# Output projection of the two later mixers computed from split operands

### What is the reference?

```python
def token_mixer(h, w_in, ..., w_out, cos, sin):
    proj = h @ w_in
    ...
    return jnp.concatenate([o_nsa, o_fox, o_moba], axis=-1) @ w_out

for l in range(DEPTH_2):
    ...                                   # feed-forward 1
    h = ada_norm(x, norm_g[l, 1], ...)
    x = x + mod[:, 1, 2][:, None, :] * token_mixer(h, w_in[l], ..., w_out[l], cos, sin)
    ...                                   # feed-forward 2
```

### What was edited?

The weights and the attention output are split for the projection, and each of its 32 products becomes three of fp32r. ScalarE copies the weights' high parts in eight pieces of 128x1024 in the steps 4, 6, 8, 10 and 12 to 15 of the attention loop, behind what it does in that step already. VectorE subtracts the low parts in the same steps and writes them over the weights; each subtraction waits for the copy of the same piece. ScalarE still copies the finished pairs, now as fp32r, and VectorE subtracts their low parts. The projection goes through token half 0 and then 1, as before.

```diff
-        o2, pt = places(6144, 2048, 4 * 384)
+        pt, = places(8192, 4 * 384)
+        o_hi, o_lo = split[:, 4096:6144], split[:, 6144:8192]
+        out_lo = [(ring_split[:, (G_LAYER + PER_LAYER * l + FC) % 2], ring_down_split[:]) for l in range(LAYERS)]
+        out_hi = [split[:, 0:4096], split[:, 12288:16384]]
...
+        OUT_BESIDE = {4: 0, 6: 1, 8: 2, 10: 3, 12: 4, 13: 5, 14: 6, 15: 7}
...
+            def out_products(l, t, h, k):
+
+                if t == 0:
+                    pe.wait_ge(w_low, low_at(l, PIECES2 + 4 * h + k // 2))
+                    if h == 0:
+                        pe.wait_ge(o_ready, 8 * l + k + 1)
+                a, w = slice(k * S + t * P, k * S + (t + 1) * P), slice(k * 512, (k + 1) * 512)
+                mm(bank[2 * t + h], o_hi[:, a], out_hi[h][:, w], start=(k == 0), stop=False, skip_group_check=True)
+                mm(bank[2 * t + h], o_hi[:, a], out_lo[l][h][:, w], start=False, stop=False, skip_group_check=True)
+                return mm(bank[2 * t + h], o_lo[:, a], out_hi[h][:, w], start=False, stop=(k == KD - 1), skip_group_check=True)
+
+            def project_split(l, n, begun):
+
+                for t in range(NT):
+                    for h in range(2):
+                        for k in range(begun if t == 0 and h == 0 else 0, KD):
+                            last = out_products(l, t, h, k)
+                        last.then_inc(bank_full, 1)
+                        if t == 1 and h == 0:
+                            transposes(n, 0)
...
-                        project_start(g + 6, lhs, 2 * l + 3, (0,), o_ready, 8 * l)
+                        out_products(l, 0, 0, 0)
...
-                project(g + 6, lhs, 2 * l + 3, o_ready, 8 * l, n + 1, 4)
+                project_split(l, n + 1, 4)
...
+                def high_out(u):                                   # ScalarE
+
+                    if u == 0:
+                        act.wait_ge(slot_full[g % 2], full_count(g + 6))
+                    if u == 4:
+                        act.wait_ge(side_loaded, 16 * (2 * l + 3))
+                    src = (ring[:, g % 2], side)[u // 4]
+                    c = slice(u % 4 * 1024, u % 4 * 1024 + 1024)
+                    f(out_hi[u // 4][:, c], src[:, c], ACT.Copy).then_inc(w_high, 1)
...
                     for pair, p in LAST_OF_PAIR.items():
                         if p + 5 == i:
                             act.wait_ge(pv_full, U + p + 1)
-                            f(o2[:, pair * S:(pair + 1) * S], bank[O_BANK[pair % 2]][:, 0:S], ACT.Copy).then_inc(o_ready, 1)
+                            f(o_hi[:, pair * S:(pair + 1) * S], bank[O_BANK[pair % 2]][:, 0:S], ACT.Copy).then_inc(o_high, 1)
+                    if i in OUT_BESIDE:
+                        high_out(OUT_BESIDE[i])
...
-                for i in range(4, NP + 3):
-                    turned(i - 3)
+                def low_out(u):                                    # VectorE
+
+                    src = (ring[:, first % 2], side)[u // 4]
+                    c = slice(u % 4 * 1024, u % 4 * 1024 + 1024)
+                    dve.wait_ge(w_high, low_at(l, PIECES2 + u))
+                    tt(out_lo[l][u // 4][:, c], src[:, c], out_hi[u // 4][:, c].bitcast(F32), ALU.subtract).then_inc(w_low, 1)
+
+                for i in range(4, NP + 5):
+                    if i < NP + 3:
+                        turned(i - 3)
                     if i < NP:
                         maxima(i)
                     if i < NP + 1:
                         scales(i - 1)
+                    for pair, p in LAST_OF_PAIR.items():
+                        if p + 5 == i:
+                            c = slice(pair * S, (pair + 1) * S)
+                            dve.wait_ge(o_high, 8 * l + pair + 1)
+                            tt(o_lo[:, c], bank[O_BANK[pair % 2]][:, 0:S], o_hi[:, c].bitcast(F32), ALU.subtract).then_inc(o_ready, 1)
+                    if i in OUT_BESIDE:
+                        low_out(OUT_BESIDE[i])
```

More of the change, by code:

```diff
@@ L292, in build @@
         hT = sb("hT", [P, KD, S])
+        with nc.sbuf_tensor("ring_split", [P, 2, SLOT], F32R) as ring_split:
+            pass
         ring = sb("ring", [P, 2, SLOT])
+        with nc.sbuf_tensor("ring_down_split", [P, 4 * D], F32R) as ring_down_split:
+            pass
         ring_down = sb("ring_down", [P, 2, 2 * D])
@@ L563, in build @@
         pv_full = sem("pv_full")
+        o_high = sem("o_high")
         o_ready = sem("o_ready")
@@ L593, in build @@
         CM_G, CM_2 = len(T1), len(T1) + len(TG)
-        PIECES2 = 20
+        PIECES2, OUT_PIECES = 20, 8
+        OUT_BESIDE = {4: 0, 6: 1, 8: 2, 10: 3, 12: 4, 13: 5, 14: 6, 15: 7}
         def low_at(l, p):
-            return 37 + (PIECES2 + 1) * l + 2 + p
+            return 37 + (PIECES2 + OUT_PIECES + 1) * l + 2 + p
         DONE_MIX1, DONE_FFN1, DONE_A, DONE_MIX2, DONE_B, PER_LAYER_DONE = 0, 4, 7, 10, 14, 10
@@ L1006, in project @@
                         last.then_inc(bank_full, 1)
-                        if t == 1 and h == (n == 1):
+                        if t == 1 and h == 1:
                             transposes(n, 0)
@@ L1453, in mixer2 @@
                 pe.wait_ge(cm_evac, base + 16)
-                lhs = lambda k, t: o2[:, k * S + t * P:k * S + (t + 1) * P]
                 for i in range(3, NP + 4):
@@ L1457, in mixer2 @@
                         pe.wait_ge(s_max, U + NP)
-                        project_start(g + 6, lhs, 2 * l + 3, (0,), o_ready, 8 * l)
+                        out_products(l, 0, 0, 0)
                     if i == NP + 2:
-                        project_start(g + 6, lhs, 2 * l + 3, (1,), o_ready, 8 * l)
+                        out_products(l, 0, 0, 1)
                     if i == NP + 3:
-                        project_start(g + 6, lhs, 2 * l + 3, (2, 3), o_ready, 8 * l)
+                        out_products(l, 0, 0, 2)
+                        out_products(l, 0, 0, 3)
                     if i < NP + 3:
```

### What did one profiled run look like?

How to read it: one execution, slowest core, us unless ns; L and a number is a source line. 1 busy time by engine, 2 the same in 40 slices (tenths; PEclk the granted TensorE clock), 3 DMA queues, 4 the chain that set the end, 5 groups by cost and what they waited for, 6 DMA issues and landing times.

```text
span 1693.9 us, 31871 instructions
## 1 busy us (share of the span) xinstructions
PE 1619.6 (96%) x13130; PEld 1440.8 (85%) x13130; DVE 1087.4 (64%) x1763; ACT 674.7 (40%) x1003; POOL 228.9 (14%) x292
## 2 busy tenths in 40 slices
PE   3999988898999989999999999999999999999997
PEld 3998778785999989999896699999999888589997
DVE  5985455464677757787656467776878666454544
ACT  3443433402433353333446433335333355543333
POOL 0431345131300000000015000000000012300000
PEclk9999999999999999999999999999999999999999
DMA  9853110285778728876540488765787542154540
GB/s 390 345 226 125 50 52 4 70 296 203 287 289 325 313 81 327 311 301 244 211 166 2 160 325 326 293 265 218 294 331 286 229 189 95 55 224 162 210 160 39
DMA packets 49928, 359.15 MB, mean 212 GB/s; under 512 B 5536, under 2 KB 6304, under 8 KB 29856
## 3 DMA queue, kind: packets, MB, share of 16 engines
q1 hardware_dynamic: 49824, 357.68, 55.1%
HBM read 356.61 MB, written 1.05 MB: 211 GB/s over the span
## 4 chain that ended last, share of the span: by engine, by line
PE 87%; DVE 5%; issue 3%; DMA 2%; POOL 1%; ACT 1%; SPq 0%; POOLq 0%; ACTq 0%; DVEq 0%
PE psum L852 11%; PE psum L851 11%; PE psum L850 11%; PE psum L866 5%; PE psum L867 5%; PE psum L868 5%; PE psum L1005 4%; PE psum L822 4%; PE psum L918 3%; PE psum L1271 2%; PE psum L954 2%; PE psum L955 2%; PE psum L956 2%; DMA arena<-in_ada_head 2%; PE psum L1291 1%
## 5 line engine op out<-in xcount | busy, mean ns | idle before, releaser
L850 PE MATMUL psum<-split 128*128 128x256 f32 x1600 | 453.0, 283 | 0.0
L852 PE MATMUL psum<-split 128*128 128x256 f32 x1600 | 452.8, 283 | 0.0
L851 PE MATMUL psum<-split 128*128 128x256 f32 x1600 | 452.8, 283 | 0.0
L850 PEld LDWEIGHTS psum<-split 128*128 128x128 f32 x1600 | 307.0, 192 | 1.8
L851 PEld LDWEIGHTS psum<-split 128*128 128x128 f32 x1600 | 307.0, 192 | 1.7
L852 PEld LDWEIGHTS psum<-split 128*128 128x128 f32 x1600 | 307.0, 192 | 0.0
L1935 DVE TENSOR_TENSOR split<-ring,split 128x2048 fp32r<-128x2048 f32 x100 | 228.6, 2290 | 58.4 <-ACT split L1510 53.6
L1510 ACT ACTIVATE split<-ring 128x2048 fp32r<-128x2048 f32 x100 | 190.6, 1911 | 177.6 <-PE psum L852 149.4
L1957 DVE TENSOR_TENSOR split<-ring_down,split 128x2048 fp32r<-128x2048 f32 x55 | 126.0, 2291 | 122.8 <-ACT split L1518 122.8
L1904 DVE CUSTOM_DVE_ANT_0 arena<-arena,c_row 128x1024 f32<-128x1024 f32 x144 | 167.6, 1220 | 0.0
L1518 ACT ACTIVATE split<-ring_down 128x2048 fp32r<-128x2048 f32 x55 | 105.3, 1915 | 136.6 <-PE psum L868 136.6
(11 more groups left out here) (440 smaller groups left out, 2946.2 us busy)
## 6 DMA issues: line engine op xcount, KB each, us to landing
ring<-in_up SPq DMA_DIRECT2D x55, 2048.0 KB, 10.3
arena<-in_ada SPq DMA_DIRECT2D x168, 512.0 KB, 6.4
ring_down<-in_down SPq DMA_DIRECT2D x55, 1024.0 KB, 4.9
ring<-in_in SPq DMA_DIRECT2D x19, 2048.0 KB, 8.5
ring<-in_gates SPq DMA_DIRECT2D x4, 2048.0 KB, 8.6
arena<-in_ada_head SPq DMA_DIRECT2D x4, 1536.0 KB, 18.6
ring_down<-in_w_out SPq DMA_DIRECT2D x3, 2048.0 KB, 12.1
ring<-in_w_out SPq DMA_DIRECT2D x3, 2048.0 KB, 8.7
```

Source lines behind the costliest of these rows:

```text
L850: mm(dst, up_hi[:, h, a], h_hi[:, kt_], start=(kt_ == 0 and j % 2 == 0), stop=False, skip_group_check=True)
L851: mm(dst, up_hi[:, h, a], h_lo[:, kt_], start=False, stop=False, skip_group_check=True)
L852: last = mm(dst, up_lo[:, h, a], h_hi[:, kt_], start=False, stop=(kt_ == KD - 1), skip_group_check=True)
```

### What were the times without the change?

| what | value |
|---|---|
| median of 3 runs (lowest to highest) | 1695.8 us (1694.45 to 1697.83) |
| profiled execution: its own time, its span | 1695.68 us, 1693.9 us |
| TensorE, VectorE, ScalarE, GpSimd busy, share of the span | 96%, 64%, 40%, 14% |
| chain that ended last: TensorE, VectorE | 87%, 5% |
| attention loop of the first layer, 895.0 to 931.5 us: TensorE, VectorE, ScalarE, GpSimd busy | 34.92, 21.94, 25.45, 20.51 us |
| one step of that loop on VectorE: maxima (915.9 to 917.3), copy of a turned half (917.29) | 1.4 us, 0.52 us |
| one copy of a pair out of PSUM on ScalarE (921.56) | 0.36 us |
| starts of the turns of the steps 6 to 12 on TensorE | 903.08, 905.98, 908.44, 912.80, 916.58, 919.47, 921.93 us |
| projection of the first layer behind the loop, 931.5 to 956.7 us: TensorE busy | 25.20 us |

### What happened to the run time?

Run time went up by 0.96%.

| | before | with the change |
|---|---|---|
| median (lowest to highest) | 1696.82 us (1694.45 to 1700.5, 4 runs) | 1715.04 us (1712.42 to 1716.59, 4 runs) |
| ratio, 95% interval | | 1.0096 (1.0077 to 1.0116): slower by about 1%, clear of the spread |
| profiled execution: its own time, its span | 1695.68, 1693.9 us | 1716.59, 1714.8 us |
| attention loop, start of the first turn to start of the last value product, layer 1 / 2 | 36.5 / 36.5 us | 48.7 / 49.3 us |
| from there to the gate row of the next feed-forward, layer 1 / 2 | 41.0 / 41.0 us | 36.1 / 36.1 us |

The last two rows are differences of starts in TensorE's timeline (930.74 − 894.25, 971.72 − 930.74, and so on); the gate row is the first one that reads `mod_gate`, right ahead of the feed-forward. The loop loses 12.2 and 12.8 us, the projection gains 4.9 in each layer: 15.2 us net in the two mixers.

The account below looks back on a forecast made before the run. TensorE was taken to bound the attention loop and projection; a projection start some 11 us later plus a 0.7 us wait, less 5 us saved, gave +6 to +6.7 us a layer, about +12 in all: 1708.0 us, range 1698 to 1714.

Parts of the forecast that it names:

- The forecast's step: Attention loop, steps 4, 6, 8, 10: VectorE stands through exponentials (1.77 us), pair's copy (0.36), high copy (0.96) before subtracting.
- The gain of the projection: Projection behind the loop: three fp32r matmuls (about 0.68 us) replace a native 0.858; 5.7 us a layer over 32 products.
- The period of two steps: Attention loop, one subtraction's end to the next: 3.8 us copy and maxima, 4.2 exponentials to subtraction, 0.5 handing over; about 8.5.
- The forecast's pieces: Added split work in the attention loop: a piece should cost ScalarE about 0.96 us and VectorE 1.15.
- followed the engines to 11: Following the engines through all loop steps, the projection starts some 11 us later in each layer.
- A wait that did not come: Projection start: it waits 0.7 us for the last pair's low part.
- the forecast's net: Loop loss and wait, less 5 us saved behind the loop: +6 to +6.7 us a layer.

### Why was the prediction right?

The forecast was slower, 1708 us, with a range from 1698 to 1714; measured were 1715.04 against 1696.82 us, 18.2 us more where 12 were forecast. The median lies 1.0 us above the range. The forecast started from 1695.8 us, and the measured ratio of 1.0096 makes 1712.1 us of that, inside it.

- **The main cause: VectorE waits in the attention loop for work that ScalarE does last in the same step.** The forecast's step was that the subtraction of the weights' low parts stands behind ScalarE's exponentials, its copy of a finished pair and its high copy, and holds back the copy of the next turned half that TensorE needs. With these subtractions moved one step later, and nothing else changed, the kernel took 1695.19 us (0.9985 of before, 0.9969 to 1.0001) instead of 1.0096 of before; the attention loop, 36.5 us before, fell from 48.7 and 49.3 to 40.6 us in each layer. So the order of the weights' subtractions is worth 8.1 and 8.7 of the 12.2 and 12.8 us that the loop had lost (the clock's part, told below, among them). Another 1.2 us a layer came back with these subtractions left out. The Trainium skill ("TensorE: Matmul & The Clock Gate", section "Architectural detail: the array is 16× 32×32, not 1× 128×128") says that the queues of ScalarE and VectorE are strictly first in, first out. The trace agrees: VectorE stood 1.92 and 0.53 us before the two subtractions of step 8, and its next copy came behind them, at 929.77 us, though the turn to be copied had begun at 925.19.
- **The gain of the projection.** Forecast as 0.858 us for a native product less 0.68 for three fp32r matmuls, 5 us a layer behind the loop. It is 4.9 us in both layers (41.0 to 36.1 us from the loop's last value product to the next feed-forward). The Trainium skill ("FP8 and Floating Point Precision", section "TensorE Precision Notes") gives true float32 four passes; three matmuls instead of four passes would be 0.75 of the time, an estimate from that figure. The measured ratio is 0.68 / 0.858, or 0.79: a quarter of a native product is 0.2145 us, while an fp32r matmul starts every 0.227.
- **The period of two steps.** The forecast counted about 8.5 us from one such subtraction to the next, two steps later, against 5.4, 8.1 and 5.4 us between TensorE's turns before (it read the last two as 8.0 and 5.5). TensorE's turns that wait for VectorE came at 911.48, 921.01, 930.47 and 938.75 us in the first layer, 1454.45, 1462.89, 1474.00 and 1482.29 in the second: 9.5, 9.5, 8.3 and 8.4, 11.1, 8.3 us apart. Taking the lower of the two layers each time gives 8.4, 9.5 and 8.3 us. The longest holds the first unit of the second attention (fox), whose scores take three times the matmuls (24 instead of 8) and keep VectorE waiting another 1.1 us. The forecast's pieces were a little small: a high copy took 1.05 us and not 0.96, a subtraction 1.23 and not 1.15. By the lower values the three periods make 7.3 us of the loop's loss, the steps ahead of them 2.5 and those behind them 1.3: 11.1 us, where the forecast had followed the engines to 11. It does not tell how its 11 us split, so how much of that closeness is luck stays open.
- **A term that was missing: TensorE's clock.** The excess of the other layer (9.53 − 8.44 and 11.11 − 9.46 us) lies where the granted clock was at its lower level of 1.2 GHz after TensorE had stood for VectorE. The three such stretches with the change (first the stretch and its length, then busy times of TensorE, its weight loads, VectorE, ScalarE and GpSimd; the clock is the third value from the end, 1.00 being 2.4 GHz; the edges take in some of the upper level):

```profile
911.40:918.10 6.70, 6.62 (x34) 4.41 (x34) 3.55 (x24) 4.27 (x19) 3.61 (x8) 0.52 0.01 2
938.70:942.10 3.40, 3.35 (x16) 2.30 (x17) 1.90 (x12) 2.14 (x9) 1.90 (x4) 0.56 0.00 0
1464.50:1468.00 3.50, 3.50 (x24) 2.50 (x24) 0.69 (x5) 1.83 (x9) 1.82 (x4) 0.60 0.00 0
```

  Before the change the clock read 1.00 in both loops. This adds an estimated 1.1 us in the first layer and 1.65 in the second, worked out from the pairs of periods. The stretch from 938.7 us adds nothing: from its turn to the next one that waits for VectorE the first layer takes 6.96 us (938.75 to 945.71) and the second, at the upper level, the same (1482.29 to 1489.25). Without the clock's part the two mixers' net loss is 12.4 of the 15.2 us, which is the sum that was forecast.
- **A wait that did not come.** The forecast let the projection wait 0.7 us for the last pair's low part. It did not: the 20 products behind the last value product take 13.76 us (949.68 to 963.44), 0.69 each, with no wait among them. Without this wait the forecast's net is 6 us a layer; measured without the clock's part it is 6.2.
- **What is left.** Of the 18.2 us the mixers explain 15.2, which lies inside the interval of the measured difference (13.1 to 19.7 us by 1.0077 and 1.0116). In the two profiled executions, 20.9 us apart, the first loop also began 5.9 us later with the change, in code that the change does not touch; behind the first mixer they differ by no more than 0.2 us outside the second. The clock, the third value from the end, ahead of the loop, before:

```profile
220.00:240.00 20.00, 14.49 (x389) 13.51 (x388) 11.04 (x26) 6.74 (x17) 12.55 (x19) 0.91 0.30 108
240.00:260.00 20.00, 17.88 (x538) 16.11 (x540) 10.75 (x28) 6.54 (x18) 7.66 (x15) 1.00 0.01 3
```

  and with the change:

```profile
220.00:240.00 20.00, 15.43 (x325) 14.28 (x324) 8.14 (x21) 6.75 (x17) 9.56 (x15) 0.79 0.29 107
240.00:260.00 20.00, 18.69 (x420) 16.74 (x419) 9.32 (x21) 5.05 (x13) 6.60 (x11) 0.78 0.01 2
```

  In seven profiles with the same code up to there the loop began between 894.3 and 900.7 us, and the kernel before itself spread from 1693.7 to 1701.4 us over the later runs. Whether the remaining 3 us of the median are this spread was not settled.

### What carries over to other kernels?

Work put beside a loop can cost more by where it stands in each engine's order than by its busy time: the same instructions made this kernel 0.96% slower than before, and with the weights' subtractions one step after the copies that they wait for, no slower. Of the loop's loss of 12.2 us in the first layer, 8.1 hung on that order. When an instruction waits for another engine, look at what that engine does ahead of the awaited work in the same step, and at who waits behind the waiting one. Before moving a consumer later, see which buffer it sets free: the pairs' subtraction a step later made TensorE wait for a PSUM bank.

### What did the runs show of the hardware?

Waits of 2.4 to 2.7 us in a stretch where TensorE is otherwise busy can cost more than themselves. With the change the granted clock was at 1.2 GHz until about 917.8 us behind a wait of TensorE of 2.41 us (it read 0.50 from 911.4 to 912.9, the first turn behind it), and until about 941.7 us behind one of 2.52 us; in both it had fallen before the wait ended (0.84 from 910.0 to 911.4 and 0.81 from 937.5 to 938.7, where TensorE did nothing). In the second layer, behind a wait of 2.67 us, the turn at 1462.89 us still ran at the upper level and the clock fell about a microsecond later (0.50 from 1464.5 to 1467.0). It is not so each time: waits of 2.41 and 2.51 us in the second layer left the turns behind them, at 1454.45 and 1482.29 us, at 0.84 and 0.85 us and the clock at 1.00. A turn of six transposes took 1.51 us at the lower level and 0.82 to 1.03 at the upper. Nor does a lower clock always cost time: the stretch to 941.7 us cost none, as told above.
